# Reversed-row bias bands used as they are loaded, in three attentions of a three-block transformer kernel

## The edit

The bands stay reversed, and no turning block is left. Queries are split into their parts backward within each tile of 128, and the output is written backward within each tile where the channel-major result leaves the bank; keys and values keep their order. The masks are built reversed on the host. In the even layer the eight bands land in one slot each of `ring` and `ring_hi`; the slab of `ev_w_out` for the other slot is issued beneath the attention without bias, the second beneath the biased one once the first four heads' bands are read, and the first operands of the biased attention are split in the last pair of the one before it. In the odd layer GpSimd adds the column mask to four bands at the end of the projection and to four inside the attention, and the first operands are split at the end of the projection. In block 3 the two maps use 64 rows each of an unpadded operand, both maps' scores are issued together, and the fourth band is loaded inside the attention.

```diff
-    q, k = np.arange(P)[:, None] % 64, np.arange(64)[None]
+    q, k = np.arange(P)[::-1, None] % 64, np.arange(64)[None]
...
+        def backward(v):
+            return v.rearrange("p (b c) -> p b c", c=P)[:, :, ::-1]
+        def in_tiles(v):
+            return v.rearrange("p (b c) -> p b c", c=P)
...
+                    act.activation(in_tiles(q_hi(i)), backward(q_pair(i)), ACT.Copy, scale=scale).then_inc(rounded.sem, 1)
...
+                    dve.scalar_tensor_tensor(in_tiles(q_lo(i)), backward(q_pair(i)), scale, in_tiles(q_hi(i)).bitcast(F32), ALU.mult, ALU.subtract).then_inc(staged.sem, 1)
...
                         def finish(i):
...
+                            if band is not None:
+                                dve.tensor_tensor(in_tiles(out_of(i)), backward(o_ps[i % 2][:]), backward(factor[:, i % 2, :]), ALU.mult).then_inc(outdone.sem, 1)
+                                return
...
-            q_hi, k_hi, q_lo, k_lo = (lambda i, b=b: b[0:96, 2 * i:2 * i + 2, :] for b in parts)
+            q_hi, k_hi = (lambda i, b=b: b[0:96, i % 2 * 2:i % 2 * 2 + 2, :] for b in parts[0:2])
+            q_lo, k_lo = (lambda i, b=b: b[0:96, 2 * i:2 * i + 2, :] for b in parts[2:4])
...
# block 3's scores: both maps of a query tile together, 64 rows each
-                        def score(i, u):
-                            if u == 0:
+                        def score(i, b):
+                            if b == 0:
                                 pe.wait_ge(staged.sem, staged.done(i))
-                            pe.wait_ge(scores_left.sem, scores_left.freed(i * U + u, 4))
-                            m, own = u % 2, slice(u // 2 * P, u // 2 * P + P)
+                            own = slice(b * P, (b + 1) * P)
+                            pe.wait_ge(maxed.sem, maxed.freed(i * U + 2 * b + 1, 4))
                             for n, (q, k) in enumerate(((q_hi, k_hi), (q_lo, k_hi), (q_hi, k_lo))):
-                                keys_of = k(i)[:, 0:keys(u)] if ops else k(i)[:, m, :]
-                                last = nc.tensor.matmul(sc_ps[u % 4][:, 0:keys(u)], q(i)[:, m, own], keys_of, start=n == 0, stop=n == 2)
-                            last.then_inc(scored.sem, 1)
+                                for m, hp in enumerate(heads):
+                                    last = nc.tensor.matmul(sc_ps[(2 * b + m) % 4][:, 0:keys(2 * b)], q(i)[hp, own], k(i)[hp, 0:keys(2 * b)], start=n == 0, stop=n == 2)
+                                    if n == 2:
+                                        last.then_inc(scored.sem, 1)
...
-        def masked_chunk(dve, flat, c, add):
...
-        def upright(band, heads, here, ops, add=None, raw=None):
...
+        def masked_band(pool, rows, add):
+            v = rows.rearrange("p (a c) -> p a c", c=64)
+            return pool.tensor_tensor(v, v, add[:].unsqueeze(1).broadcast_to([P, BAND // 64, 64]), ALU.add)
...
# even layer
+        band_a = [b[:, 1 - out_slot, 0:4 * BAND].rearrange("p (h j) -> p h j", h=4)[:, hd, :] for b in (ring, ring_hi) for hd in range(4)]
...
             def bands_in(sp):
                 for hd in range(8):
-                    sp.dma_start(*toeplitz_rows(band_raw, tab_a, hd)).then_inc(bands_a.sem, 16)
+                    sp.dma_start(*toeplitz_rows(band_a, tab_a, hd)).then_inc(bands_a.sem, 16)
                 bands_a.advance(8)
-                sp.wait_ge(bands_a.sem, bands_a.done(-1))
+                issue(sp, g_ev_out, 0, (0, out_slot))
...
+            def first_on_act(act, i, u):
+                if i == 3 and u in (3, 5):
+                    ops_a["act"](act, 0, u // 2 - 1)
...
-            upright(band_a, 8, bands_a, ops_a, raw=band_raw)
+            def next_slab(sp):
+                sp.wait_ge(maxed.sem, maxed.done(2 * 8 - 1))
+                issue(sp, g_ev_out, 1, (0, 1 - out_slot))
...
# odd layer
+                    for n in range(2):
+                        ops_d["act"](act, 0, n)
+                def mask_early(pool):
+                    pool.wait_ge(bands_here.sem, bands_here.done(8))
+                    for hd in early_heads:
+                        masked_band(pool, band[:, hd, :], colmask).then_inc(pool_did.sem, 1)
...
-            upright(band, 8, bands_here, ops_d, add=colmask)
+            def mask_late(pool):
+                pool.wait_ge(padded.sem, padded.done(7))
+                for hd in range(4, 8):
+                    masked_band(pool, band[:, hd, :], colmask).then_inc(pool_did.sem, 1)
+            def band_d_here(dve, i):
+                dve.wait_ge(pool_did.sem, pool_did.done(2 * i + 1))
...
# block 3
-                    ops_3 = pair_operands(ctx, HD, lambda i, m: dq[m * HD:m * HD + HD, i, :], lambda i: dk[:, i, :], HD ** -0.5, homes=(hd_cut, q_rest))
-                    upright(band, 4, mp["band"], ops_3, raw=band_raw)
+                    ops_3 = tiled_operands(ctx, lambda i: dq[:, i, :], lambda i: dk[:, i, :], HD ** -0.5, home=hd_cut)
...
+                    heads_to_channels(o_tok, ss, 1.0 - LAM_INIT, lambda dve, k, ps: dve.tensor_scalar(in_tiles(hd_t[:, k, :]), backward(ps[:]), vec("da_norm", k), None, ALU.mult),
```

More of the change, by code:

```diff
@@ L734, in load_stage @@
             loaded.advance(len(pairs))
-        def pair_operands(ctx, rows, q_of, k_pair, scale, homes=None):
-            more_f, more = sb_both(ctx, "more_operands", [P, 4, S])
[L739 to L765, removed]
@@ L892, in peak @@
                                 dve.wait_ge(exped.sem, exped.freed(u, 4))
+                                if band_here and b == 0 and m == 0:
+                                    band_here(dve, i)
                                 if band is not None:
@@ L990, in _ @@
                             beneath(sp)
+                    if masked:
+                        @block.gpsimd
+                        def _(pool):
+                            masked(pool)
                 for c in (scored, maxed, exped, pturned):
@@ L997, in pair_attention, with causal_attention @@
                 rounded.advance(2 * PAIRS)
-        def attention(pairs, rows, q_of, k_of, scale, v_of, vdim, store, band=None, ops=None, causal=False, wide=None, at=None, beneath=None, each_pair=None, act_extra=None, dve_extra=None):
+        def causal_attention(pairs, v_of, vdim, store, band, ops, at, beneath, last_band, act_extra, dve_extra):
             U, AHEAD = 8, 2
             with ExitStack() as ctx:
[L1006 to L1010, removed]
+                probs, probs_t, biased = at
+                q_hi, k_hi, q_lo, k_lo = ops["parts"]
+                heads = [slice(0, 64), slice(64, 128)]
                 negmax, den, recip = sb(ctx, "negmax", [P, 2]), sb(ctx, "den", [P, U]), sb(ctx, "recip", [P, U])
                 sc_ps, pt_ps, o_ps = bank[0:2] + bank[6:8], bank[2:4], bank[4:6]
-                scores_left = maxed if band is not None else exped
-                parts = 3 if ops else 2
+                parts = ops["n"]
                 def keys(u):
-                    return (u // 2 + 1) * P if causal else S
+                    return (u // 2 + 1) * P
                 def over_pairs(eng, body):
@@ L1061, in pair @@
                             for u in range(U):
-                                ahead(score, i, u, last)
+                                if u % 2 == 0 and u // 2 + 1 < ST:
+                                    score(i, u // 2 + 1)
+                                elif u % 2 == 0 and not last:
+                                    score(i + 1, 0)
                                 turn(i, u)
@@ L1066, in pair @@
                             mix(i, U - 1)
-                        for u in range(AHEAD):
-                            score(0, u)
+                        score(0, 0)
                         over_pairs(pe, pair)
@@ L1087, in peak @@
                             dve.wait_ge(exped.sem, exped.freed(i * U + u, 2))
[L1088 to L1093, removed]
+                            if i == pairs - 1 and u == 0:
+                                last_band(dve)
+                            w0 = (3 - u // 2) * P
+                            dve.tensor_tensor_reduce(biased[:, b, 0:keys(u)], sc_ps[u % 4][:, 0:keys(u)], band(i)[:, w0:w0 + keys(u)], -1.0, 3.0e38,
+                                                     ALU.add, ALU.min, negmax[:, b:b + 1]).then_inc(maxed.sem, 1)
                         def finish(i, u):
@@ L1103, in pair @@
                                 ahead(peak, i, u, last)
[L1104 to L1110, removed]
+                                if 2 <= u < 2 + parts and not last:
+                                    ops["dve"](dve, i + 1, u - 2)
+                                dve_extra(dve, i, u)
                                 if u >= 2:
@@ L1114, in pair @@
                             finish(i, U - 1)
-                        for n in range(0 if ops else parts):
-                            stage(0, n)
+                        for n in range(parts):
+                            ops["dve"](dve, 0, n)
```

(133 more changed lines are left out.)

55 lines of the change are left out of this document (18 added, 37 removed).

## What the kernel has to compute

```python
# block 1, even layer (8 heads of 64)
a_out = _dilated_mixture(qa, ka, va, t5_bias)   # softmax(q k^T * hd**-0.5 + bias(q - k), masked) v
b_out = _mla(...)                                # no bias
x = x + jnp.concatenate([a_out, b_out], -1) @ ev_w_out[j]
...
# block 1, odd layer (8 heads of 64)
c_out = _spatial_gating(...)
s = jnp.einsum('bcqhd,bacmhd->bhcqam', qb, kblk) * scale
s = s + bias                                     # rpb[key row - query row, key column - query column]
s = jnp.where(col_mask[:, :, None, :], s, NEG_INF)
...
# block 3 (4 heads, two score maps of 64 each), causal
def probs(qb, kk):
    s = jnp.einsum('bhqd,bhkd->bhqk', qb, kk) * scale + bias   # t5 bucket of query - key
    return jax.nn.softmax(jnp.where(mask, s, NEG_BIG), axis=-1)
a = probs(qb1, k1) - lam * probs(qb2, k2)
return jnp.einsum('bhqk,bhkd->bhqd', a.astype(v.dtype), v)
```

## Where the time went without the edit

| | us |
|---|---|
| time, median of 3 runs | 3539.23 |
| lowest, highest | 3538.28, 3539.6 |
| the profiled execution's own time | 3538.42 |
| its span | 3536.6 |
| PE busy | 3269.5 (92%) |
| DVE busy | 2035.6 (58%) |
| ACT busy | 921.8 (26%) |
| POOL busy | 461.2 (13%) |
| mean granted clock | 0.967 |

### Its profile

The page is one execution under the profiler, slowest core; times in us unless marked ns, Lnnn a source line. Parts: engine busy times, 40 slices in busy tenths (PEclk is TensorE's granted clock), DMA queues, the critical chain, the costliest instruction groups (busy, mean ns, idle before and its releaser), DMA issues. The chain is left out here.

```text
span 3536.6 us, 50558 instructions
## 1 busy us (share of the span) xinstructions
PE 3269.5 (92%) x21206; PEld 2646.9 (75%) x21206; DVE 2035.6 (58%) x2636; ACT 921.8 (26%) x1633; POOL 461.2 (13%) x353
## 2 busy tenths in 40 slices
PE   7998999999899999899969879999989789899998
PEld 6776788778578877788658878787868578688786
DVE  6567444543754454799766654343455665688734
ACT  2146101111512231222344431321110550100104
POOL 0000111000015552000134430000110000100001
PEclk9999999999999999999989999999999899999999
DMA  3211223224225543322100003222223102222221
GB/s 134 64 43 49 72 95 96 100 88 116 45 96 172 186 161 106 102 96 84 63 29 3 4 8 114 96 95 95 96 73 118 53 25 72 96 95 95 75 98 72
DMA packets 210401, 298.61 MB, mean 84 GB/s; under 512 B 32802, under 2 KB 111278, under 8 KB 210062
## 3 DMA queue, kind: packets, MB, share of 16 engines
q1 hardware_dynamic: 210190, 295.59, 24.9%
HBM read 291.25 MB, written 4.32 MB: 84 GB/s over the span
## 5 line engine op out<-in xcount | busy, mean ns | idle before, releaser
L460 PE MATMUL bank<-h_hi_cut,ring_hi_cut 128*128 128x512 f32 x1928 | 760.1, 394 | 37.6 <-PEq L728 12.7
L460 PE MATMUL bank<-h_hi_cut,ring_cut 128*128 128x512 f32 x1928 | 754.2, 391 | 0.0
L460 PE MATMUL bank<-h_cut,ring_hi_cut 128*128 128x512 f32 x1832 | 717.1, 391 | 0.0
L513 DVE CAST ring_hi_cut<-ring 128x4096 fp32r<-128x4096 f32 (+5 forms) x97 | 199.0, 2051 | 642.7 <-DMA ring<-in_ffn_w_gu 139.0
L460 PEld LDWEIGHTS bank<-h_hi_cut,ring_hi_cut 128*128 128x128 f32 x1928 | 363.9, 189 | 119.1 <-issue 29.4
L460 PEld LDWEIGHTS bank<-h_hi_cut,ring_cut 128*128 128x128 f32 x1928 | 363.5, 189 | 78.4
L460 PEld LDWEIGHTS bank<-h_cut,ring_hi_cut 128*128 128x128 f32 x1832 | 345.8, 189 | 74.2 <-issue 2.2
L515 DVE TENSOR_TENSOR ring_cut<-ring,ring_hi_cut 128x4096 fp32r<-128x4096 f32 (+5 forms) x97 | 380.6, 3924 | 7.3
L460 PE MATMUL bank<-hidden_cut,ring_hi_cut 128*128 128x512 f32 x848 | 323.7, 394 | 0.0
L335 POOL TENSOR_TENSOR work<-work 128x512 f32<-128x512 f32 x35 | 53.7, 1534 | 1294.9 <-ACT work L319 1294.7
L460 PEld LDWEIGHTS bank<-hidden_cut,ring_hi_cut 128*128 128x128 f32 x848 | 159.7, 188 | 39.9 <-issue 1.2
(11 more groups left out here) (635 smaller groups left out, 5791.6 us busy)
## 6 DMA issues: line engine op xcount, KB each, us to landing
ring<-in_ffn_w_gu SPq DMA_DIRECT2D x44, 1024.0 KB, 6.8
ring<-in_w_in SPq DMA_DIRECT2D x21, 2048.0 KB, 7.6
ada_w<-in_ada_w SPq DMA_DIRECT2D x12, 2048.0 KB, 8.0
ring<-in_w_up SPq DMA_DIRECT2D x22, 1024.0 KB, 6.5
ring<-in_w_ff_in SPq DMA_DIRECT2D x8, 2048.0 KB, 8.4
ring<-in_w_ff_out SPq DMA_DIRECT2D x8, 2048.0 KB, 7.9
ring<-in_ffn_w_down SPq DMA_DIRECT2D x8, 1536.0 KB, 6.7
ring<-in_w_out SPq DMA_DIRECT2D x6, 2048.0 KB, 8.0
```

What stands on the lines that cost most here:

```text
L460: last = nc.tensor.matmul(to, lhs, rhs, start=st and q == 0, stop=sp_ and q == len(parts) - 1)
L513: dve.tensor_copy(high, whole)
```

## Expected

TensorE was taken to bound the kernel at three places, each turning block costing nearly its own length; 15.0 + 18.0 + 2 + 5.3 + 4 - 2.5 = 41.8, so 3539.2 - 41.8 = 3497.4, predicted as 3498, between 3488 and 3510.

## Measured

Faster: a run takes 0.86% less time than it did.

The changed kernel took 3509.32 us, the median of 4 runs (3505.17 to 3510.29), against a median of 3539.31 of 4 runs before (3538.28 to 3539.6). The ratio is 0.9914, with a 95% interval of 0.9902 to 0.9925: 30 us faster.

What follows compares the result with a forecast made beforehand.

Steps and rivals of the forecast that it cites:

- Even layer, 15.0 forecast: Before the even layer's attention: operands split earlier, so it starts at 273.73, where turning began, instead of 288.73; gain 15.0.
- Odd layer, 18.0 forecast: Before the odd layer's attention: SP issues late bands until 898.45, attention starts at 899.2 instead of 917.22; gain 18.0.
- the boundary: Odd layer: about 0.8 allowed for the block boundary between the end of SP's late band issues and the attention's start.
- Block 3, 7.4 less 2.1: Before block 3's attention: 7.4 of turning goes, but two copies and a subtraction, about 2.1, stay in sequence; gain 5.3.
- The two terms inside the attentions: Gains of 2 from fewer VectorE masks in the odd layer and 4 from unpadded scores in block 3.
- VectorE's six masks in the odd layer: Odd layer's attention: VectorE loses six masks of 0.62, 3.5 in all, of which 2 is counted as gain.
- Unpadded scores in block 3: Block 3's attention: part of TensorE's work halves, each pair loses a copy and a subtraction; gain 4 over four pairs.
- The allowance of 2.5: Subtracted because TensorE arrives at two attentions after a pause and with less work that could absorb it; 2.5.
- The feared way to a slower kernel: Some 36 backward reads of 0.65, each three times as long, return 47 to the path: 3544; chance of slower 0.01.

Runs made afterwards that it cites:

- a second timing: The changed kernel, unaltered, timed again against the kernel before: 3505.58 us, ratio 0.9902 (0.9886 to 0.9919).
- the second trace: Profile of the changed kernel, unaltered, run a second time; that timing's median was 3505.58 us against 3538.68 before.
- the first trace: Profile of the changed kernel's first timing, whose median was 3509.32 us; the profiled execution itself took 3505.17.

## Review

### Why the prediction was right in direction and range, and where its sum missed

The forecast was 3498, between 3488 and 3510, from a gain of 41.8. The kernel gained 30.0 (3539.31 to 3509.32) and 33.1 in a second timing, about a quarter less than was summed. The first median stands 0.7 inside the end of the range, so the range was hit narrowly.

The main cause is as predicted. The three blocks that turned the bands stood ahead of each attention, and nothing of the attention ran beneath them; the gain is their serial length, in the odd layer with the wait for the last bands (6.3 before its first matmul) in it. When blocks with equally many and equally large matmuls were put back into the changed kernel, only copying the bands, it took 3544.0 instead of 3505.6, 38.4 more, and was slower than the original.

Point by point:

- Even layer, 15.0 forecast: the attention began 13.48 earlier by the times of the trace, 14.8 once the 1.3 are added that this execution had lost ahead of it. Right.
- Odd layer, 18.0 forecast, on the ground that the issue of the late band loads would still hold the projection's block: 17.6 in one trace and 18.0 in another. The size was right. The wait was the predicted one in the second trace: there the issues ended last, at 885.63, and the attention began 0.87 later, where 0.8 had been taken for the boundary. In the first trace it was another: the issues ended at 869.57 + 12.04 = 881.61 and the attention began at 883.10, for the last split of its operands, behind transposes that took 3.32 at half clock instead of 1.94, ended at 882.6.
- Block 3, 7.4 less 2.1 for splitting the first operands in sequence, 5.3 forecast: 5.0.
- The two terms inside the attentions are where the sum missed. VectorE's six masks in the odd layer were counted at 2: the later pairs gained 0.4 to 1.3 by where one cuts them, and the attention as a whole, from first score to last product, went from 56.2 to 57.2 in one trace and 56.3 in another, so it gained nothing. Even with TensorE at full clock, its waits ahead filled with matmuls, it took 56.0: taking the masks off VectorE and putting them onto GpSimd brought 0.2 together. Unpadded scores in block 3 were counted at 4: the attention went from 60.6 to 61.1. The largest miss is "Unpadded scores halve a part of TensorE's work and each pair loses one copy and one subtraction; I count 4": with TensorE at full clock they bring 2.4 (58.2 against 60.6, with matmuls put into the waits ahead), and in the kernel as changed the half clock took 2.9 back.
- The allowance of 2.5 for TensorE arriving at the attentions after a pause pointed at the right place, without naming the clock, and was too small. The half clock cost 1.2 in the odd layer's first pair (12.5 against 11.3 when its waits were filled) and 2.9 in block 3, and in one of two traces it took 1.8 in the even layer's first pair (12.1 at a clock of 0.72 against 10.3 at 1.00). With the waits ahead of two attentions filled, the kernel took 3500.1 instead of 3505.6, though it does more work.
- Not in the sum at all: adding the mask on GpSimd during the attention. It cost 0.5 us in the first pair (12.5 against 12.0 with the late mask all but left out, one execution, both at a mean clock near 0.72).
- The feared way to a slower kernel, that reading backward is several times slower than reading forward, did not come: VectorE's product of the bank and the factor takes 0.684 us backward (before 0.685 in the same layer), ScalarE's scaled copy 0.624 (0.622), and the low part of the queries 0.686 (0.687).

In numbers of the first trace: -14.8 - 17.6 - 5.0 + 1.0 + 0.5 = -35.9 in and around the three attentions, where the forecast had -41.8. The span differs by 33.7; the 2.2 between lie outside. They are a balance of larger ones: by equal matmuls the changed kernel lost 1.3 ahead of the first step, gained 3.0 from the start of the even layer's biased attention to the odd layer's gating, and lost 2.5 between the odd layer's attention and block 3 and 1.4 behind block 3's. The equal matmuls drift apart where one trace stands at half clock and the other does not; no run holds these stretches fixed. The further 4 us from that profiled execution (3505.2) to the median of its timing (3509.3) are not explained: the slower executions of that timing had no lower mean clock (0.963).

The clock is read from the rows: in the 11 us before block 3's attention the granted clock was 0.91 with the turning in place and the attention's first 13.9 us then ran at 1.00; without it, 0.51 in the 13 us before and 0.50 in the first 12 us. The same 13 us of code had 0.74 before the change, so the changed kernel also came to this place with a lower clock. The Trainium skill, "TensorE: Matmul & The Clock Gate", section "The HAM clock gate", says that half rate is the default and that activity releases it. The traces agree: with extra matmuls in the waits block 3's first 12 us ran at a clock of 1.00 instead of 0.50, with 74 matmuls instead of 51. Dense work ahead did not hold the clock by itself: in the kernel with the copying blocks put back the mean of block 3's first 12 us was 0.72, behind 16 dense passes and then a wait of 2.87 for the first operands. How much of that fall is the wait, and how much the attention's first pair, whose score matmuls now run two at a time on 64 rows, was not separated.

GpSimd against VectorE: the subtraction of two SBUF tiles took 1.54 us while GpSimd masked a band and 0.69 at other times, while VectorE's maximum, which reads one bank and one SBUF tile, stayed at 0.69 beneath the same masks. The Trainium skill, "SBUF — State Buffer", section "Who interferes with whom", says that a VectorE instruction with two SBUF inputs contends with a GpSimd instruction that reads SBUF, and that one with at most one such input, outside the two-port performance modes, does not; the trace agrees.

### What to carry to other kernels

Work that stands alone between two stages, such as turning a table into the order that the next stage wants, was worth its full serial length here; carry the odd order through the reads and writes that are there anyway, where here it cost nothing. But dense work ahead of a sparse stage can also hold TensorE's clock up: when it goes, look at the granted clock of the next ten microseconds, and price that stage at half clock. A saving of work inside a pipeline that waits on three engines in turn can be worth less than the busy times suggest: here 2.4 of the 4 counted on in block 3 and 0.2 of the 2 in the odd layer, at full clock, and less than nothing at half clock.

### What the runs showed of the hardware that was not expected

- Useless matmuls made the kernel faster: seven and a quarter matmuls of 128x512 in TensorE's waits brought the median from 3505.6 to 3500.1 us and the mean granted clock from 0.961 to 0.967.
- The clock fell inside a stage whose waits are short: with the copying blocks put back, behind waits of 0.61 and 1.10 us in the odd layer's attention, TensorE stood at half clock for 3.4 us, though it had been busy 9.00 of the 12.10 us ahead at full clock.
- A GpSimd addition over 128x896 took 2.1 us, and beneath four of them in a row a VectorE instruction that read two SBUF tiles took 1.54 us instead of 0.69, and 2.60 us in the kernel with the copying blocks.
